# Scaling by a diagonal matrix in the transpose, in place of scaling before it

**Profile.** How to read it: one execution, slowest core, us unless ns; L and a number is a source line. 1 busy time by engine, 2 the same in 40 slices (tenths; PEclk the granted TensorE clock), 3 DMA queues, 4 the chain that set the end, 5 groups by cost and what they waited for, 6 DMA issues and landing times.

```text
span 1441.4 us, 23158 instructions
## 1 busy us (share of the span) xinstructions
PE 1325.3 (92%) x7974; PEld 824.2 (57%) x7974; DVE 516.5 (36%) x1344; ACT 285.7 (20%) x711; POOL 62.1 (4%) x271
## 2 busy tenths in 40 slices
PE   5889899987899999999999999998879899999998
PEld 1544245644565666666665543665446567767775
DVE  1103687865354111011112078777534611100112
ACT  0011124334213101000003112433432220000001
POOL 1100000001001000000001000000100100000000
PEclk8999999999899999999999999999989999999999
DMA  8798979999943767886862677899995537675663
GB/s 297 200 304 264 295 239 337 348 303 319 307 153 119 263 211 263 304 311 245 325 219 112 211 270 237 313 343 301 318 313 188 197 136 254 217 281 204 214 231 131
DMA packets 189566, 363.80 MB, mean 252 GB/s; under 512 B 22912, under 2 KB 140360, under 8 KB 187786
## 3 DMA queue, kind: packets, MB, share of 16 engines
q1 hardware_dynamic: 165200, 350.19, 70.7%
q10 hardware_dynamic: 24250, 12.14, 3.3%
HBM read 354.17 MB, written 58.40 MB: 286 GB/s over the span
## 4 chain that ended last, share of the span: by engine, by line
PE 44%; issue 37%; DVE 5%; SPq 5%; DMA 4%; DVEq 2%; ACT 2%; ACTq 1%; POOLq 0%; POOL 0%
PE psf L1001 15%; PE psf L1415 10%; PE psf L1330 4%; SPq L483 4%; DMA ring<-in_tiles 3%; PE psf L1187 3%; PE psf L1023 2%; DVE m L1573 1%; DVEq L1576 1%; PE psf L1230 1%; PE psf L1072 1%; PE psf L1398 1%; PE psf L1327 1%; PE psf L1100 1%; ACT S L886 1%
## 5 line engine op out<-in xcount | busy, mean ns | idle before, releaser
L1001 PE MATMUL psf<-hT,ring 128*128 128x320 f32 x1440 | 400.7, 436 | 10.2 <-DMA ring<-in_tiles 8.5
L1001 PEld LDWEIGHTS psf<-hT,ring 128*128 128x128 f32 x1440 | 271.2, 191 | 139.7 <-issue 19.7
L1415 PE MATMUL psf<-big,ring 128*128 128x320 f32 x1024 | 278.4, 433 | 4.8 <-DMA ring<-in_tiles 2.7
L1415 PEld LDWEIGHTS psf<-big,ring 128*128 128x128 f32 x1024 | 193.6, 190 | 90.6 <-issue 5.2
L1791 DVE TENSOR_TENSOR big<-sq 128x320 f32<-128x320 f32 x64 | 31.5, 492 | 253.1 <-ACT sq L970 252.8
L1499 DVE TENSOR_SCALAR rstd<-psf,adaT 128x256 f32<-128x256 f32 x32 | 15.4, 483 | 250.7 <-PE psf L1415 234.8
L1187 PE MATMUL psf<-big,qs 128*32 128x512 f32 x512 | 74.6, 672 | 6.6 <-issue 5.6
L1573 DVE MAX8 m<-workbuf 64x8 f32<-64x1032 f32 x64 | 78.5, 1227 | 3.4 <-issue 0.4
L1230 PE MATMUL psf<-big,ptbuf 128*32 128x128 f32 x2048 | 68.5, 289 | 11.9 <-DMA big<-in_pool_cv 10.5
L928 ACT ACTIVATE sq<-xT 128x320 f32<-128x320 f32 x32 | 15.0, 470 | 322.6 <-DVE xT L1503 322.6
L1023 PE MATMUL psf<-ring,cz 128*32 128x512 f32 x384 | 63.7, 649 | 15.0 <-DVE cz L1449 8.4
(11 more groups left out here) (181 smaller groups left out, 1194.6 us busy)
## 6 DMA issues: line engine op xcount, KB each, us to landing
ring<-in_tiles SPq DMA_DIRECT2D x284, 512.0 KB, 4.5
big<-in_cache_a SPq DMA_DIRECT2D x64, 768.0 KB, 7.2
out_cache_a<-in_cache_a SPq DMA_DIRECT2D x64, 768.0 KB, 6.0
big<-in_pool_bk SPq DMA_DIRECT2D x128, 192.0 KB, 3.7
big<-in_pool_bv SPq DMA_DIRECT2D x128, 192.0 KB, 4.7
big<-in_pool_cv SPq DMA_DIRECT2D x256, 64.0 KB, 4.2
big<-in_pool_ck SPq DMA_DIRECT2D x128, 64.0 KB, 4.1
big<-in_pool_ck ACTq DMA_DIRECT2D x128, 64.0 KB, 4.3
```

The lines of the kernel that those rows point to most:

```text
L1001: ins = pe.matmul(ps[:, 0:T], ring[:, s, k, :], rhs[:, k, :], start=k == 0, stop=k == KD - 1)
L1415: ins = pe.matmul(bank[6 + m % 2][:, 0:T], ring[:, s, k, :], uT[:, KD * q + k, :], start=q + k == 0, stop=q == 3 and k == KD - 1)
```

**Old kernel.**

| what | value |
|---|---|
| time, median of 3 runs (lowest to highest) | 1446.23 us (1443.23 to 1452.42) |
| profiled execution: its time, its span | 1443.23 us, 1441.4 us |
| busy over the span: PE, DVE, ACT | 1325.3 us (92%), 516.5 us (36%), 285.7 us (20%) |
| attention stage of layer 0, 200 to 340 us: PE, DVE busy; granted clock; DMA share | 123.62, 104.81 us; 0.95; 0.95 |
| attention stage of layer 1, 850 to 1110 us: PE, DVE busy; granted clock; DMA share | 228.76, 168.81 us; 0.95; 0.90 |
| transposes of the items (L1275), of the conditioning (L1033) | x96, x96 |

**Computes.**

```python
def adaln(c, w, b):                       # c: 9 conditioning vectors of 1024
    m = jax.nn.silu(c) @ w + b            # 1024 -> 3072
    sh, sc, g = jnp.split(m, 3, axis=-1)
    return sh[:, None], sc[:, None], g[:, None]
...
    # prompt, heads of group C: two softmax maps, their difference, then the values
    p = jax.nn.softmax(s, axis=-1)
    a = p[:, :, 0] - lam_full * p[:, :, 1]
    o = jnp.einsum('bhts,bshd->bthd', a, v_all.astype(jnp.float32))
```

**Change tried.** The softmax maps of an item are no longer scaled by the reciprocal sums in SBUF. VectorE scales the identity by them instead, into `dg` (one 128x128 diagonal matrix for each map, in memory that another buffer uses at other times), and the transpose becomes a matmul with that diagonal matrix. For group C the second map's diagonal carries minus lambda, and two matmuls accumulate the difference in PSUM. The conditioning's transpose becomes a matmul with `sumG`, a 128x32 matrix of four stacked identities made once at the start, so the four partial sums are added in the product and `ada_add` only adds the bias.

```diff
--- before.py
+++ after.py
@@ -214,6 +214,7 @@
         ring = sb("ring", [P, RING, KD, P])
         wkibuf = sb("wki", [P, KD * (P + HI)])
         wki = wkibuf[:, :].rearrange("p (k m) -> p k m", k=KD)
+        dg = wkibuf[:, 0:4 * P].rearrange("p (m q) -> p m q", m=4)
         acc = wkibuf[:, 0:2 * T].rearrange("p (e t) -> p e t", e=2)
         big = sb("big", [P, 2 * SLOT])
         kv = big[:, :].rearrange("p (s w) -> p s w", s=2)
@@ -251,6 +252,7 @@
         par_all = sb("par_all", [P, DEPTH, NPAR])
         gain = sb("gain", [P, KD, NCOND])
         shift = sb("shift", [P, KD, NCOND])
+        sumG = sb("sumG", [P, G])
         sq = sb("sq", [P, 2, T])
         rstd = sb("rstd", [P, T])
         tmp = sq[:, 0, :]
@@ -320,6 +322,7 @@
         dist_sb = sem("dist_sb")
         sig_exp = sem("sig_exp")
         silu_done = sem("silu_done")
+        sum_set = sem("sum_set")
         lam_sum = sem("lam_sum")
         lam_exp = sem("lam_exp")
 
@@ -1030,7 +1033,8 @@
                 if n:
                     pe.wait_ge(ada_set, n)
                 for q in range(4):
-                    ins = pe.transpose(bank[4][:, P * q:P * q + P], adarow[:, P * q:P * q + P], ident[:])
+                    ins = pe.matmul(bank[4][:, G * q:G * q + G], adarow[:, P * q:P * q + P], sumG[:], start=True,
+                                    stop=True)
                 ins.then_inc(ada_tp, 1)
 
             def sums(l, j):
@@ -1052,6 +1056,7 @@
                     for c, (u0, u1) in enumerate(((0, 512), (512, 1024), (1024, NDIST))):
                         pe.matmul(bank[c][0:H, 0:u1 - u0], relb[:], big[0:34, u0:u1], start=True, stop=True
                                   ).then_inc(dist_ps, 1)
+                    pe.wait_ge(sum_set, 1)
                 if n >= 4 and n % 4 == 0:
                     ada_turn(n // 4 - 1)
             ada_turn(3)
@@ -1271,9 +1276,11 @@
                     pe.wait_ge(i_out.sem, i_out.free(l, n))
                     for kt in range(w // P):
                         for e in range(2):
-                            m = e if g < 6 else 2 * e
-                            ins = pe.transpose(bank[7][:, 2 * P * kt + P * e:2 * P * kt + P * e + P],
-                                               S[:, 1, w * m + P * kt:w * m + P * kt + P], ident[:])
+                            own = (e,) if g < 6 else (2 * e, 2 * e + 1)
+                            for m in own:
+                                ins = pe.matmul(bank[7][:, 2 * P * kt + P * e:2 * P * kt + P * e + P],
+                                                S[:, 1, w * m + P * kt:w * m + P * kt + P], dg[:, m, :],
+                                                start=m == own[0], stop=m == own[-1])
                     ins.then_inc(i_tp.sem, 1)
 
                 def item_outputs(n):
@@ -1448,10 +1455,14 @@
             dve.wait_ge(zeroed, 1)
             dve.tensor_tensor(cz[:, :, 0:NCOND], cT[:], sgm[:], ALU.mult).then_inc(silu_done, 1)
             dve.wait_ge(ld_first, N_FIRST)
+            dve.tensor_tensor(sumG[:], ident[:, 0:G], ident[:, G:2 * G], ALU.add)
             dve.tensor_tensor(lp.rearrange("p (l e) d -> p l e d", e=2), lamb[:, :, 0::2, :], lamb[:, :, 1::2, :],
                               ALU.mult)
             dve.drain()
+            dve.tensor_tensor(sumG[:], sumG[:], ident[:, 2 * G:3 * G], ALU.add)
             dve.tensor_reduce(ls[:], lp, AX_X, ALU.add).then_inc(lam_sum, 1)
+            dve.drain()
+            dve.tensor_tensor(sumG[:], sumG[:], ident[:, 3 * G:4 * G], ALU.add).then_inc(sum_set, 1)
             for c, (u0, u1) in enumerate(((0, 512), (512, 1024), (1024, NDIST))):
                 dve.wait_ge(dist_ps, c + 1)
                 dve.tensor_copy(distb[:, u0:u1], bank[c][0:H, 0:u1 - u0]).then_inc(dist_sb, 1)
@@ -1478,15 +1489,13 @@
                 j, q = (1 if kind == "mlp" else 0), i // 4
                 dve.wait_ge(ada_tp, ada_group(t) + 1)
                 to = adaT[:, 2 * l + j, 4 * q:4 * q + 4, :]
-                groups = bank[4].rearrange("p (c g n) -> p c n g", c=4, g=4)[:, :, 0:NCOND, :]
+                ps = bank[4][:, 0:4 * G].rearrange("p (c n) -> p c n", n=G)[:, :, 0:NCOND]
                 b0 = P_ADA + 24 * j + 4 * q
-                dve.tensor_reduce(to, groups, AX_X, ALU.add)
-                dve.drain()
                 bias = repeat(par_all[:, l, b0:b0 + 4], NCOND)
                 if q < 2:
-                    ins = dve.tensor_tensor(to, to, bias, ALU.add)
+                    ins = dve.tensor_tensor(to, ps, bias, ALU.add)
                 else:
-                    ins = dve.scalar_tensor_tensor(to, to, 1.0, bias, ALU.add, ALU.add)
+                    ins = dve.scalar_tensor_tensor(to, ps, 1.0, bias, ALU.add, ALU.add)
                 ins.then_inc(ada_set, 1)
 
             for g in range(4):
@@ -1703,14 +1712,12 @@
                     dve.wait_ge(i_exp.sem, i_exp.done(l, n))
                     dve.reciprocal(rsi[:, 0:maps], smi[:, 0:maps])
                     dve.drain()
-                    of = lambda m: S[:, 1, w * m:w * m + w]
-                    for m in range(0, maps, 1 if g < 6 else 2):
-                        ins = dve.tensor_scalar(of(m), of(m), rsi[:, m:m + 1], None, ALU.mult)
-                    if g >= 6:
-                        dve.tensor_scalar(rsi[:, 1:maps:2], rsi[:, 1:maps:2], par_all[:, l, P_NLAM:P_NLAM + 1], None, ALU.mult)
-                        dve.drain()
-                        for m in range(0, maps, 2):
-                            ins = dve.scalar_tensor_tensor(of(m), of(m + 1), rsi[:, m + 1:m + 2], of(m), ALU.mult, ALU.add)
+                    for m in range(maps):
+                        if g >= 6 and m % 2:
+                            ins = dve.tensor_scalar(dg[:, m, :], ident[:], rsi[:, m:m + 1], par_all[:, l, P_NLAM:P_NLAM + 1],
+                                                    ALU.mult, ALU.mult)
+                        else:
+                            ins = dve.tensor_scalar(dg[:, m, :], ident[:], rsi[:, m:m + 1], None, ALU.mult)
                     ins.then_inc(i_p.sem, 1)
 
                 def item_out(n):
```

**Predicted.** The prediction took TensorE as nearly always busy in the attention stages, waiting mostly for VectorE's placing of outputs. Minus 2 to 3, plus 3, minus 1.5 gave about minus 1 us: from 1446.23 to 1445 us, range 1437 to 1452.

**After the run.** Run time went up by 0.58%.

| | before | after |
|---|---|---|
| median of 20 runs each | 1448.29 us | 1455.44 us |
| ratio, 95% interval | | 1.0058 (1.0040 to 1.0077) |
| profiled execution: time, span | 1443.23, 1441.4 us | 1457.15, 1455.0 us |

The ratio is worth 8.4 us (5.8 to 11.2). The two profiled executions lie 13.9 us apart: that of before is 5 us under its median, that of after 2 us above.

A forecast was written before the change was run, and what follows sets the result against it.

The forecast's parts named there:

- the 1% that was given nine chances in ten: Whole kernel: chance 0.90 of a time within 1% of before, 0.06 faster by over 1%, 0.04 slower by over 1%.
- that a plain f32 matmul costs about as much as a transpose: TensorE: four transposes take 0.61 us, four plain f32 matmuls of twice the columns 1.13 us, so equal columns cost about equal.
- 3 us of added TensorE time for the items: Attention items on TensorE: four-map items need 24 more matmuls over both layers, adding some 3 us.
- minus 1.5 us for the conditioning: Conditioning: about 0.5 us from a removed reduction on the path at the start, plus 1 us from narrower matmuls.
- The removed reductions: Conditioning on VectorE: 24 reductions of 305 ns go, mostly hidden; about 0.5 us on the path at the start.
- the narrower matmuls: Conditioning on TensorE: products still load full 128x128 weights, so only 1 us of saving is counted.
- Some 6 us of shorter work, 2 to 3 us of it in time: Attention items on VectorE: about 6 us less work in both layers; only the part ahead of a wait counts, 2 to 3 us.
- The strongest way to the other side: 120 item matmuls each pay 0.11 us more, 13 us, VectorE's savings hidden: 1460 us; slower by over 1% had chance 0.04.

**Why the prediction was wrong.**

The change made the kernel 8.4 us slower (5.8 to 11.2). The forecast was 1445 us in a range of 1437 to 1452, about 1 us faster than before; the median came to 1455.44 us, outside it, though within the 1% that was given nine chances in ten. Some 2 us of the distance lie in the base: the three runs of before that it started from had a median of 1446.23 us, the 20 runs 1448.29 us.

**The main cause is the conditioning's narrow product.** Each of the 24 conditioning groups ends in a turn on TensorE; the change makes its four transposes into products with a 128x32 sum matrix. With that matrix made 128 columns wide and the rest of the change kept, the kernel took 1.0010 of the time before (0.9985 to 1.0035), against 1.0058 (1.0040 to 1.0077) with the narrow one. The conditioning's part alone points the same way, though its intervals overlap: 1.0039 (1.0018 to 1.0060) narrow, 1.0008 (0.9985 to 1.0032) wide. The narrow product leaves no more records in the profile than the wide one, 192 in both, and its turn is no longer, 0.82 to 1.01 us against 0.90 to 1.09 us at TensorE's higher clock level. So the loss does not lie in the turns themselves.

**By which way the narrow form costs is not shown; the record points to TensorE's clock.** The granted clock, averaged over the span and over all executions of a kernel, was 0.970 with the narrow product and 0.976 with the wide one in the conditioning's part alone, 0.975 and 0.980 in the whole change. Among 98 executions of the kernel before, 0.001 less of it went with about 1.0 us more, so these gaps are worth some 6 and 5 us by estimate; the times differ by 4.4 and 6.9 us. This is a correlation: no run changed the clock and nothing else, and why the narrow product has the lower clock is open. It is not the lower level at each layer's first projection alone, the work that comes next behind two of the turns. Its 96 records took 31.8 us before, 33.3 us with the change, 28.8 us with the wide product in the conditioning's part alone, but 30.6 us with the whole change made wide. Four unread transposes ahead of each narrow turn's products raised the mean clock to 0.980, but the kernel stayed at 1.0066 (1.0037 to 1.0095), with 10.6 us of added transposes, by their length, on TensorE. The added records as such cost far less than they last: with the transposes of before issued three times, 192 more, the kernel took 1.0018 (0.9993 to 1.0044). Narrow and wide also differ in the PSUM columns written and read, and in the size of the sum matrix, which moves the buffers placed behind it. Only the run with two wide turns and 22 narrow ones has the larger matrix with mostly narrow products; at 1.0028 (0.9997 to 1.0059) it decides nothing.

**The step that failed first: that a plain f32 matmul costs about as much as a transpose.** The prediction took four records of a row of the profile for four matmuls. They were two matmuls, each recorded as two passes with a weight load each. The conditioning and the items now have 432 passes where 192 transposes stood, and TensorE is busy 1352.8 us in place of 1325.3. The prediction's 3 us of added TensorE time for the items should have been 17.7 us, by the turns' lengths in the trace after. This misreading did not by itself bring the loss: the same passes with the wide product cost 1.5 us (-2.2 to 5.1).

**The step that failed in the sum: minus 1.5 us for the conditioning.** It came out as 5.6 us slower (2.6 to 8.7) with the conditioning's part alone. The removed reductions were hidden, as the prediction said for most of them: with products of 128 columns the kernel took 1.0007 with the reductions kept and 1.0008 without them. But the narrower matmuls, for which 1 us of saving was counted, hold the loss.

**VectorE's work shrank as forecast; what that is worth in time is not settled.** Some 6 us of shorter work, 2 to 3 us of it in time, was the forecast. With the diagonals built but the transposes left in place, VectorE was busy 511.5 us (516.5 before), TensorE's wait for VectorE to place the attention units' outputs fell from 26.7 to 21.6 us, and the time came to 0.9984 (0.9958 to 1.0011), which includes the forecast's 2 to 3 us and no gain at all.

**The items cost nothing net, and that this was forecast is luck.** The prediction set 3 us of TensorE's time against 2 to 3 us of VectorE's. The items' part alone came to 0.9997 (0.9972 to 1.0021), but by another way: 12.6 us more of TensorE's busy time and 13.5 us less of its idle time in the profile. Of this, 7.7 us were waits for VectorE's placing (26.7 to 19.0 us), so its longer turns in part took the place of waits. The mean granted clock was also higher, 0.977 against 0.973.

**The strongest way to the other side had the mechanism and the wrong place.** The prediction named it: an f32 product takes twice a transpose's time, and the 120 item matmuls would pay 13 us, to 1460 us. The double passes are in the trace; the items did not pay for them.

**What to carry to other kernels.**

Read the count of a row against the program's loop before pricing an instruction by it: here one f32 matmul leaves two records with a weight load each, a transpose one. Added TensorE time need not come out as time: 17.7 us of it in the items cost nothing measurable, in a stage where TensorE had been waiting for VectorE. Narrowing a matmul whose weights stay 128x128 shortened its turn by only 0.08 us of 0.90, and the kernel was slower with it, so it is worth trying the full width as well before keeping the narrow one. Compare the granted clock over many executions beside the time: here it told the narrow product from the wide one in both pairs.

**What the runs showed of the hardware that had not been expected.**

Products of 32 columns and of 128 take nearly the same turn here: four of them, eight records in the profile, last 0.97 and 1.05 us. Each record has a 128x128 weight load beside it, 192 ns in the median, where a transpose's takes 141 ns.

TensorE's time and the kernel's time came far apart: 20.0 us more in the row of the conditioning's transposes, issued three times, made 2.6 us (-1.0 to 6.4). The mean granted clock was 0.978 in these executions and 0.973 before, so added transposes went with a higher clock.

The level of the clock at a layer's first projection differs between kernels that run the same instructions there: its 32 records of layer 0 took 8.9 us, none over 508 ns, at the higher level, 2.4 GHz, or 10.4 us with some of up to 873 ns, at the lower, 1.2 GHz. Ahead of the projection TensorE had run a turn of the conditioning and then waited 1.3 to 2.1 us. With transposes issued three times, or products of 128 columns, in that turn, the shorter time was seen at 8 of 10 first projections; with four plain transposes or the narrow product alone at none of 10; with both in one turn at 1 of 2.
